# Modulation weights in 2 MiB pairs and a fourth slot for x's weights, in a hybrid RG-LRU and pooling block on eight cores

## The chip, the cores and the metric

The kernel runs on all 8 cores of one Trainium2 chip, each on its own 64 of the 512 positions. The metric is the device time of the slowest core in microseconds. Before the change it is 1113.86 us, the median of three runs (1112.56 to 1114.74).

## The reference

One layer, d_model 2048, 512 positions, 8 recurrent heads of 256 channels, all in float32:

```python
mod = silu(c) @ ada_w + ada_b                     # 2048 x 12288: sh1, sc1, gt1, sh2, sc2, gt2
h = rms_norm(x, norm_mix_g) * (1 + sc1) + sh1
x_rnn, g_rnn, x_pool, g_br = split(h @ w_in + b_in)
ya = rg_lru(causal_dwconv(x_rnn), ...) * gelu(g_rnn)      # 8 heads, a scan along the positions
yb = multiscale_pool(x_pool, ...)
merged = gate_a * (ya @ proj_a) + gate_b * (yb @ proj_b)
x = x + gt1 * (merged @ w_out)
h = rms_norm(x, norm_ffn_g) * (1 + sc2) + sh2
u_act, u_lin = split(causal_dwconv(h @ w_up))
x = x + gt2 * ((silu(u_act) * u_lin) @ w_down)
return rms_norm(x, final_g)
```

Only `mod` reads `ada_w`, 96 MiB of it. The blocks sc1 and sh1 are needed for the first `h`; the other eight are not needed before the heads are done.

## The kernel before, in words

Each core reads all the weights once, some 368 MB, in an order that `stream()` writes out (lines 140 to 157). The unit is a weight piece of 128 partitions x 2048 float32 (1 MiB). SP's queue issues every weight transfer, in that order, in `load` (line 523): it waits until the units that last lay in the destination have been used, and then issues. So one wait holds back all that stands behind it.

The raw weights lie in slots 0 to 10 of 1 MiB; `slots()` (line 166) gives each unit its slot. Modulation units (`ada`) take slots 0 to 6 in turn, with slot 10 as an eighth while the first four blocks are loaded; x's weights (`x`, and the first chunk `gr` 0) take slots 7, 8 and 9 in turn; the heads' gate weights (`g`, half a unit) take slot 10. From chunk `gr` 1 on, units come as pairs of 2 MiB with rows of 16384 bytes, through four pairs of slots (`PAIRS`, line 56); a pair waits for both units that last lay there. `single()` (line 160) says which units come alone: all of `ada`, `x`, `g`, `pw`, `gr` 0 and the last `dn`.

How a unit is used. `ada`: a block has 8 units of 256 rows; some are multiplied on TensorE (`unit_sum`, L629: units 2, 4 and 7 of the eight late blocks, units 1, 3, 4, 6 and 7 of the four early ones), the others on VectorE (`macs`, L1184 and L1181). The others, which are products in three parts: ScalarE rounds the raw unit into its high part (`high`, L875), VectorE takes the difference into its low part over the raw slot (`weight_low`, L1170), TensorE multiplies (L604 to L606, L610 to L612). So a slot is free when VectorE or TensorE is through with it.

Stages. First the four early blocks, with the norm of x. In the entrance to the heads, ScalarE makes the second half of `h` tile by tile (`h_half`, L892 and L896) and splits x's second half for head 1, `("x", 1, 1)`, in the middle of it; VectorE makes the tiles' low parts (`h_low`, L1163) and does rows of block 4 between them; TensorE's `window_half(0, 1)` follows the tiles. Then eight heads: in head h TensorE does the gates of head h - 1, x's product for head h + 1 and its units of block 4 + h; VectorE the convolution, the recurrence and its five units; ScalarE the splits and the activations. SP's order in a head is unit 0, x's second half for head h + 1, units 1 and 2, the gate weights, units 3 and 4, x's first half for head h + 2, units 5 to 7 (in head 1 the gate weights come after unit 4). Then come the chunks `gr`, `xp`, the gates and projections, `wo`, and the feed-forward part (`ua`, `ul`, `dn`), a stream of pairs with the same split.

Of the kernel before, what the change touches and what calls it, by code (L numbers as in the profile page):

```python
# [22 lines left out]
P = 128  # L23
SEQ, D, D_FF = 512, 2048, 5632
HEADS, TAPS, FFN_TAPS = 8, 4, 3
# [14 lines left out]
GROUPS = FT // QT  # L40
HC = D // HEADS
UNIT = QT * MC
LANE = EXT
AC = 1024
AT = UNIT // AC
AQ = NT // AT
# [4 lines left out]
SLOTS = 13  # L51
LATE_HI = 9
G_SLOT = LATE_HI + 1
ADA_SLOTS, X_SLOTS = (0, 1, 2, 3, 4, 5, 6), (7, 8, 9)
EARLY_HI = (LATE_HI + 2, LATE_HI + 3)
PAIRS = ((5, 6), (0, 1), (2, 3), (7, 8))
POOL_W_SLOT = 4
LATE_HI_ORDER = (LATE_HI, LATE_HI + 2, LATE_HI + 3, LATE_HI + 1)


# [28 lines left out]
BLOCKS = [m * 2 + q for q in range(2) for m in (SC1, SH1)]  # L89
EARLY = len(BLOCKS)  # L90
# [17 lines left out]
def chunks():  # L108

    c = [("gr", 0), ("gr", 1), ("xp", 0), ("xp", 1), ("gr", 2), ("gr", 3)]  # L110
    for n in range(NQ):
        c += [("gb", n), ("ga", n), ("pb", n), ("pa", n)]
    c += [("wo", n) for n in range(NQ)]
    for g in range(GROUPS):
        c += [("ua", g), ("ul", g)]
        if 0 < g < GROUPS - 2:
            c += [("dn", g - 1)]
        if g == GROUPS - 1:
            c += [("dn", g - 2)]
    return c + [("end", n) for n in range(NQ)]  # L120


def units_of(chunk):

    name, n = chunk
    if name == "end":
        return [("dn", GROUPS - 2, n), ("dn", GROUPS - 1, n)]
    own = [(name, n, k) for k in range(2 if name == "pb" else 4)]
    return [("pw", 0, 0)] + own if chunk == ("gb", 0) else own
# [10 lines left out]
def stream():  # L140


    s = []
    for i in range(EARLY):
        for q in range(AQ):
            s += [("ada", i, q)]
            if (i, q) in FIRST_HALVES:
                s += [FIRST_HALVES[i, q]]
    s += [("x", 0, 1)]
    for h in range(HEADS):  # L150
        ada = [("ada", i, q) for i, q in ada_of(h)]
        keys = period_keys(h)
        first = 5 if h == 1 else 3
        s += ada[:1] + keys[:1] + ada[1:first] + keys[1:2] + ada[first:5] + keys[2:3] + ada[5:] + keys[3:]
    for chunk in chunks()[1:]:
        s += units_of(chunk)
    return s


def single(key):  # L160

    name, n, k = key
    return key[:2] == ("gr", 0) or (name == "dn" and n >= GROUPS - 2) or name in ("ada", "x", "g", "pw")


def slots():

    units = stream()
    late_from = units.index(units_of(chunks()[1])[0])
    heads_from = units.index(("ada", EARLY, 0))
    raw, hi, loads, last = {}, {}, [0] * SLOTS, {}
    turns, pair = {"ada": 0, "x": 0, "late": 0, "hi": 0}, None

    def pick(ring, name):
        turns[name] += 1
        return ring[(turns[name] - 1) % len(ring)]

    for u, key in enumerate(units):
        late = u >= late_from
        if u == late_from:
            turns["hi"] = 0
        if late and key[0] != "pw":
            second = key[1] - (GROUPS - 2) if key[0] == "dn" and single(key) else key[2] % 2
            if not second:
                pair = pick(PAIRS, "late")
            slot = pair[second]
        elif key[0] == "pw":  # L190
            slot = POOL_W_SLOT
        elif key[0] == "g":
            slot = G_SLOT
        elif key[0] == "ada":
            slot = pick(ADA_SLOTS if u >= heads_from else ADA_SLOTS + (G_SLOT,), "ada")
        else:
            slot = pick(X_SLOTS, "x")
        if single(key):
            loads[slot] += 1
            raw[key] = slot, slot, loads[slot], (last.get(slot),)  # L200
        elif key[2] % 2 == 0:
            loads[slot] += 1
            raw[key] = slot, slot, loads[slot], (last.get(slot), last.get(pair[1]))
        else:
            raw[key] = slot, pair[0], loads[pair[0]], ()
        if key[0] == "g":
            hi[key] = slot, last.get(slot)
        last[slot] = key
        if key[0] not in ("ada", "g", "dn"):
            slot = pick(LATE_HI_ORDER if late else EARLY_HI, "hi")  # L210
            hi[key] = slot, last.get(slot)
            last[slot] = key
    return raw, hi
# [16 lines left out]
def build(nc):  # L230
    def dram(name, shape, kind="ExternalInput"):
        return nc.dram_tensor(name, shape, F32, kind=kind).ap()
# [5 lines left out]
    consts = dram("consts", [P, NCONST])  # L238
    gate_bias = dram("gate_bias", [EXT, NT, 2 * P])
    w_of = {  # L240
        "ada": dram("ada_w", [len(BLOCKS), AQ, P, UNIT]),
        "x": dram("w_x", [HEADS, 2, P, UNIT]),
        "g": dram("w_lru", [HEADS, 1, P, UNIT // 2]),
        "gr": dram("w_gr", [NQ, 2, P, 2 * UNIT]),
# [27 lines left out]
    with ctx:  # L272
# [7 lines left out]
        def at(name, shape, dt, offset):  # L280
            size = 4 * int(np.prod(shape[1:]))
            top[0] = max(top[0], offset + size)
            return nc.alloc_sbuf_tensor_at(name, shape, dt, offset=base + offset), offset + -(-size // 32) * 32


        raw, _ = at("raw", [P, LATE_HI + 2, UNIT], F32, 0)
# [164 lines left out]
        def used(key):  # L451

            name, a, b = key
            if name == "ada":
                return (pe_summed, pe_units.index((a, b)) + 1) if on_pe(a, b) else (mac, macs_before(a, b + 1))
            return unit_done, w_at[key] + 1

        def loaded(key, j=0):

            return (last_half_in, 16) if j else (raw_in[raw_at[key][1]], 16 * raw_at[key][2])  # L460
# [60 lines left out]
        @block.sync  # L521
        def _(sp):
            def load(key):
                slot, _, _, befores = raw_at[key]
                name, n, k = key
                for before in befores:
                    if before:
                        sp.wait_ge(*used(before))
                if single(key):
                    alone = w_of[name].shape[3] <= UNIT  # L530
                    w = w_of[name][n, k] if alone else w_of[name][n, k // 2, :, k % 2 * UNIT:(k % 2 + 1) * UNIT]
                    for j, half in enumerate(halves(key)):
                        sp.dma_start(raw[:, slot, half], w[:, half]).then_inc(loaded(key, j)[0], 16)
                elif k % 2 == 0:
                    sp.dma_start(raw[:, slot:slot + 2].rearrange("p a n -> p (a n)"), w_of[name][n, k // 2]
                                 ).then_inc(loaded(key)[0], 16)

            sp.dma_start(par[:], params).then_inc(params_in, 16)
            for q in range(NQ):
                qs = slice(q * QT, (q + 1) * QT)  # L540
                load(units[q])
                sp.dma_start(xT[:, qs], x_t[q]).then_inc(x_in[q], 16)
            sp.dma_start(const[:], consts).then_inc(consts_in, 16)
            for key in units[NQ:]:
                load(key)
                if key == ("gr", 2, 0):

                    sp.wait_ge(unit_done, w_at[("x", HEADS - 1, 1)] + 1)
                if key in (("gr", 3, 0), ("gr", 3, 2), ("gb", 0, 1), ("gb", 0, 3)):
                    n = (("gr", 3, 0), ("gr", 3, 2), ("gb", 0, 1), ("gb", 0, 3)).index(key)  # L550
                    sp.dma_start(gate_b_in[:, 4 * n:4 * n + 4], gate_bias[:, 4 * n:4 * n + 4]).then_inc(bias_in[n], 16)
                if key == ("gb", 0, 0):

                    sp.wait_ge(rec_kept, HEADS)
                    sp.dma_start(par_ffn[:], params_ffn).then_inc(ffn_in, 16)
                if key == ("gb", 1, 0):

                    sp.wait_ge(pooled_lo_made, len(WINDOWS))
                    sp.dma_start(x_own[:], x_own_t).then_inc(x_own_in, 16)
            for n in range(0, NQ, 2):  # L560
                sp.wait_ge(out_made, n + 1)
                sp.dma_start(out_t[:, n * QT:(n + 1) * QT], out_sb[:, n * QT:(n + 1) * QT]).then_inc(out_done, 16)
            sp.wait_ge(out_done, 16 * NQ)
# [1013 lines left out]
def blocks(w, cols, width, tiles):  # L1577

    w = np.asarray(w)[:, cols]
    k, n = w.shape  # L1580
    w = w.reshape(k // (tiles * P), tiles, P, n // width, width).transpose(3, 0, 2, 1, 4)
    return np.ascontiguousarray(w).reshape(n // width, k // (tiles * P), P, tiles * width)


def in_pairs(w):

    a, k, p, n = w.shape
    return np.ascontiguousarray(w.reshape(a, k // 2, 2, p, n).transpose(0, 1, 3, 2, 4)).reshape(a, k // 2, p, 2 * n)
# [65 lines left out]
```

## Time and profile before

| | us |
|---|---|
| median of the timed runs | 1113.86 |
| the profiled execution's own time | 1108.46 |
| its span, slowest core (0) | 1106.6 |
| spans of the eight cores | 1099.8 to 1106.6 |
| busy: TensorE / VectorE / ScalarE | 974.0 / 806.0 / 588.5 |
| SP's queue, share of 16 engines' span | 97.3% |

The table is read from the page's first and third parts. The profiled execution is one more run of the same program, and a few microseconds below the timed median; its span leaves out what lies before the first and behind the last instruction. A busy TensorE is not TensorE at its peak: matmuls overlap, and their ends are modelled.

### The profile page before, as it was taken

Reading aid. Unit: us, or ns where it says so; the run is one execution under the profiler, and the core shown is the slowest. Engines: PE = TensorE matmul, PEld = TensorE weight load, DVE = VectorE, ACT = ScalarE, POOL = GpSimd, SP = SyncE. Lnnn points to the kernel's source line nnn. Section 1 sums busy time; section 2 is a strip of 40 time slices with the busy share of each in tenths; the row PEclk is TensorE's granted clock in tenths of the full one; section 3 lists DMA queues with packets and bytes.
Section 4 is the critical chain, followed back from the end, with each engine's and each line's share of the span. In section 5 each row is a group of like instructions: output and inputs, shape, how many; then the busy total and the mean of one; then the engine's idle time right before and its main releaser. Section 6 shows DMA issues by size and latency. Waiting matters only on the chain.

```text
span 1106.6 us, 11057 instructions; the slowest of 8 cores (1099.8 to 1106.6 us)
## 1 busy us (share of the span) xinstructions
PE 974.0 (88%) x4312; PEld 572.5 (52%) x4312; DVE 806.0 (73%) x847; ACT 588.5 (53%) x541; POOL 4.7 (0%) x16
## 2 busy tenths in 40 slices
PE   4549689999999779999899989999898889888996
PEld 1116367777777446565555545554454445444542
DVE  3455389788898879977878888796567656756862
ACT  2131346665566778675666667674435443544631
POOL 0000000000000000000000000000000000000001
PEclk9759699999999889889999999999998899988999
DMA  9999999999999999989999999999999999999995
GB/s 293 345 345 335 339 341 340 283 342 344 338 337 337 337 346 323 335 320 337 344 336 349 348 344 332 339 338 341 349 342 341 349 340 337 349 343 342 349 341 182
DMA packets 37728, 369.37 MB, mean 334 GB/s; under 512 B 4108, under 2 KB 6060, under 8 KB 7468
## 3 DMA queue, kind: packets, MB, share of 16 engines
q1 hardware_dynamic: 37388, 368.40, 97.3%
q8 instruction: 34, 0.56, 0.2%
q14 instruction: 18, 0.15, 0.1%
q10 hardware_dynamic: 288, 0.26, 0.1%
HBM read 368.12 MB, written 0.52 MB: 333 GB/s over the span
## 4 chain that ended last, share of the span: by engine, by line
PE 51%; DMA 30%; DVE 9%; ACT 6%; issue 2%; SPq 1%; DVEq 0%; ACTq 0%
DMA raw<-w_ua 11%; PE ps L604 9%; PE ps L605 9%; PE ps L606 9%; DVE w_lo L1170 7%; DMA raw<-ada_w 7%; PE ps L610 7%; PE ps L612 6%; PE ps L611 6%; ACT w_hi L875 4%; DMA raw<-w_gb 4%; DMA raw<-w_gr 3%; PE ps L629 3%; DMA raw<-w_dn 2%; DMA raw<-w_pb 1%
## 5 line engine op out<-in xcount | busy, mean ns | idle before, releaser
L1170 DVE TENSOR_TENSOR w_lo<-raw,w_hi 128x2048 fp32r<-128x2048 f32 (+1 forms) x209 | 464.6, 2246 | 110.0 <-ACT w_hi L875 108.7
L875 ACT ACTIVATE w_hi<-raw 128x2048 fp32r<-128x2048 f32 (+1 forms) x209 | 385.2, 1874 | 225.4 <-DMA raw<-w_ua 74.6
L605 PE MATMUL ps<-w_hi,h_hi 128*67 128x512 f32 (+2 forms) x704 | 286.7, 407 | 0.0
L606 PE MATMUL ps<-w_lo,h_hi 128*67 128x512 f32 (+2 forms) x704 | 286.2, 407 | 0.0
L604 PE MATMUL ps<-w_hi,h_hi 128*67 128x512 f32 (+1 forms) x480 | 197.0, 410 | 45.3 <-DVE w_lo L1170 45.2
L1184 DVE SCALAR_TENSOR_TENSOR acc<-raw,cact,acc 128x1024 f32<-128x1024 f32 x92 | 118.0, 1283 | 52.0 <-DMA raw<-ada_w 50.3
L606 PEld LDWEIGHTS ps<-w_lo,h_hi 128*67 128x67 f32 (+2 forms) x704 | 100.8, 143 | 69.8 <-issue 8.4
L605 PEld LDWEIGHTS ps<-w_hi,h_hi 128*67 128x67 f32 (+2 forms) x704 | 101.1, 144 | 63.2 <-issue 7.4
L604 PEld LDWEIGHTS ps<-w_hi,h_hi 128*67 128x67 f32 (+1 forms) x480 | 68.4, 142 | 103.7 <-DVE w_lo L1170 60.4
L610 PE MATMUL ps<-h_hi,w_lo 128*128 128x512 f32 x256 | 104.4, 408 | 8.5 <-DVE h_lo L1163 4.8
L604 PE MATMUL ps<-w_hi,h_lo 128*66 128x512 f32 (+1 forms) x224 | 92.8, 414 | 13.2 <-DVE w_lo L1170 13.2
L611 PE MATMUL ps<-h_hi,w_hi 128*128 128x512 f32 x256 | 101.4, 396 | 0.0
L612 PE MATMUL ps<-h_lo,w_hi 128*128 128x512 f32 x256 | 101.3, 396 | 0.0
L753 PE MATMUL ps<-raw,uf 128*64 128x512 f32 x352 | 80.6, 599 | 2.7 <-DMA raw<-w_dn 2.7
L629 PE MATMUL ps<-raw,cact 128*32 128x512 f32 x352 | 53.8, 698 | 26.5 <-DMA raw<-ada_w 24.6
L610 PEld LDWEIGHTS ps<-h_hi,w_lo 128*128 128x128 f32 x256 | 49.1, 192 | 33.3 <-issue 12.6
L881 ACT ACTIVATE sums<-ps 128x512 f32<-128x512 f32 x12 | 7.2, 597 | 90.1 <-PE ps L637 90.1
L612 PEld LDWEIGHTS ps<-h_lo,w_hi 128*128 128x128 f32 x256 | 49.0, 192 | 10.8
L611 PEld LDWEIGHTS ps<-h_hi,w_hi 128*128 128x128 f32 x256 | 49.3, 192 | 9.6
L604 PEld LDWEIGHTS ps<-w_hi,h_lo 128*66 128x66 f32 (+1 forms) x224 | 32.6, 146 | 39.0 <-DVE w_lo L1170 17.0
L753 PEld LDWEIGHTS ps<-raw,uf 128*64 128x64 f32 x352 | 23.2, 136 | 45.8 <-issue 40.9
L1320 DVE TENSOR_TENSOR shift_b<-tap_sum,ps 128x4 f32<-128x4 f32 x22 | 3.4, 154 | 45.8 <-PE ps L772 45.8
(167 smaller groups left out, 781.3 us busy)
## 6 DMA issues: line engine op xcount, KB each, us to landing
raw<-ada_w SPq DMA_DIRECT2D x96, 1024.0 KB, 18.7
raw<-w_ua SPq DMA_DIRECT2D x22, 2048.0 KB, 13.5
raw<-w_ul SPq DMA_DIRECT2D x22, 2048.0 KB, 16.4
raw<-w_dn SPq DMA_DIRECT2D x18, 2048.0 KB, 12.9
raw<-w_x SPq DMA_DIRECT2D x16, 1024.0 KB, 17.1
raw<-w_gb SPq DMA_DIRECT2D x8, 2048.0 KB, 14.3
raw<-w_ga SPq DMA_DIRECT2D x8, 2048.0 KB, 15.0
raw<-w_pa SPq DMA_DIRECT2D x8, 2048.0 KB, 13.0
```

The source lines that it names most:

```text
L604: pe.matmul(out, a_lo, b_hi, start=start, stop=False)
L605: pe.matmul(out, a_hi, b_hi, start=False, stop=False)
L606: return pe.matmul(out, a_hi, b_lo, start=False, stop=stop)
L610: pe.matmul(out, w_l, b_hi, start=start, stop=False)
L611: pe.matmul(out, w_h, b_hi, start=False, stop=False)
L612: return pe.matmul(out, w_h, b_lo, start=False, stop=stop)
L629: mm = pe.matmul(ps[j * TILE:(j + 1) * TILE, ada_bank(i)], small["cact"][:, t:t + 1].broadcast_to([P, TILE]), w[:, j * MC:(j + 1) * MC], s ...
L753: mm = pe.matmul(ps[half, DOWN_BANK + n], uf[:, g % UFS, t], down_weights(key, t), start=g == 0 and t < 2, stop=g == GROUPS - 1 and t >= Q ...
L875: act.activation(hi, full, ACT.Copy).then_inc(hi_made, 1)
L881: act.activation(sums[:], ps[:, ada_bank(i)], ACT.Copy).then_inc(sums_kept, 1)
L1170: v.tensor_tensor(lo, full, hi.bitcast(F32), ALU.subtract).then_inc(lo_made, 1)
L1184: v.scalar_tensor_tensor(s, w, c, s, ALU.mult, ALU.add).then_inc(mac, 1)
```

## The change

The modulation weights of the eight late blocks (`ada`, blocks 4 to 11) come in pairs of units, 2 MiB with rows of 16384 bytes, from a tensor of their own, into the slot pairs (0,1), (2,3) and (4,5) in turn. A pair is issued at the place of its even unit, and waits for both units that last lay in its slots; its odd unit issues nothing. Slot 6 goes to x's ring, which is now 7, 8, 9, 6. The early blocks are as before. Pairs behind the heads go through (7,8), (4,5), (0,1), (2,3), and the pooling weights take slot 6.

```diff
-ADA_SLOTS, X_SLOTS = (0, 1, 2, 3, 4, 5, 6), (7, 8, 9)
+ADA_SLOTS, ADA_PAIRS, X_SLOTS = (0, 1, 2, 3, 4, 5, 6), ((0, 1), (2, 3), (4, 5)), (7, 8, 9, 6)
-PAIRS = ((5, 6), (0, 1), (2, 3), (7, 8))
-POOL_W_SLOT = 4
+PAIRS = ((7, 8), (4, 5), (0, 1), (2, 3))
+POOL_W_SLOT = 6
@@ single
-    return key[:2] == ("gr", 0) or (name == "dn" and n >= GROUPS - 2) or name in ("ada", "x", "g", "pw")
+    return key[:2] == ("gr", 0) or (name == "dn" and n >= GROUPS - 2) or name in ("x", "g", "pw") or (
+        name == "ada" and n < EARLY)
@@ slots
+        elif key[0] == "ada" and u >= heads_from:
+            if key[2] % 2 == 0:
+                ada_pair = pick(ADA_PAIRS, "ada_pair")
+            slot = ada_pair[key[2] % 2]
         elif key[0] == "ada":
-            slot = pick(ADA_SLOTS if u >= heads_from else ADA_SLOTS + (G_SLOT,), "ada")
+            slot = pick(ADA_SLOTS + (G_SLOT,), "ada")
...
-            raw[key] = slot, slot, loads[slot], (last.get(slot), last.get(pair[1]))
+            raw[key] = slot, slot, loads[slot], (last.get(slot), last.get(slot + 1))
         else:
-            raw[key] = slot, pair[0], loads[pair[0]], ()
+            raw[key] = slot, slot - 1, loads[slot - 1], ()
@@ load
-                    sp.dma_start(raw[:, slot:slot + 2].rearrange("p a n -> p (a n)"), w_of[name][n, k // 2]
-                                 ).then_inc(loaded(key)[0], 16)
+                    w = w_of["ada_late"][n - EARLY, k // 2] if name == "ada" else w_of[name][n, k // 2]
+                    sp.dma_start(raw[:, slot:slot + 2].rearrange("p a n -> p (a n)"), w).then_inc(loaded(key)[0], 16)
```

## Rows read from the trace of the kernel before

**Rows 1.** The page, part 3: queue, packets, MB, share of 16 engines.
```profile
q1 hardware_dynamic: 37388, 368.40, 97.3%
```
**Rows 2.** Stretches: us, busy us (instructions) by engine, granted clock, DMA share, GB/s.
```profile
48.00:128.00 80.00, 54.74 (x249) 26.54 (x249) 36.53 (x44) 15.45 (x22) 0.00 (x0) 0.71 1.00 340
...
240.00:366.00 126.00, 126.00 (x602) 92.89 (x601) 113.00 (x110) 77.26 (x89) 0.00 (x0) 1.00 1.00 339
413.00:445.00 32.00, 32.00 (x155) 20.99 (x154) 30.64 (x22) 27.32 (x32) 0.00 (x0) 1.00 0.96 326
...
800.00:1000.00 200.00, 177.50 (x748) 93.64 (x747) 129.86 (x151) 94.20 (x62) 0.00 (x0) 0.92 1.00 343
```
**Rows 3.** SP's own waits, 172 to 366 us: total, times, longest.
```profile
SPq L533 <- PE ps L612: 113.8, 11, 11.5
```
**Rows 4.** SP's timeline, one head: start, duration, instruction.
```profile
249.60 0.33 SPq L533 DMA_DIRECT2D raw<-w_x  x1
256.06 1.00 SPq L533 DMA_DIRECT2D raw<-ada_w  x2
268.44 0.33 SPq L533 DMA_DIRECT2D raw<-w_lru  x1
...
288.78 1.05 SPq L533 DMA_DIRECT2D raw<-ada_w  x2
```
**Rows 5.** Issues at 190.6 to 191.2 and at 203.0 us: KB, us to landing.
```profile
raw<-ada_w SPq DMA_DIRECT2D x2, 1024.0 KB, 11.8
...
raw<-w_lru SPq DMA_DIRECT2D x1, 512.0 KB, 4.7
```
**Rows 6.** ScalarE's, VectorE's, TensorE's timeline in that head: start, duration, [idle before, releaser].
```profile
266.66 1.92 ACT L875 ACTIVATE w_hi<-raw 128x2048 fp32r<-128x2048 f32 x1 [2.35 <-DMA raw<-w_x]
...
270.29 0.60 ACT L881 ACTIVATE sums<-ps 128x512 f32<-128x512 f32 x1 [1.71 <-PE ps L637]
...
269.54 2.60 DVE L1184 SCALAR_TENSOR_TENSOR acc<-raw,cact,acc 128x1024 f32<-128x1024 f32 x2 [2.30 <-DMA raw<-ada_w]
...
285.55 0.16 DVE L1195 TENSOR_TENSOR mod<-ps,par 128x8 f32<-128x8 f32 x1
...
287.66 1.06 PE L629 MATMUL ps<-raw,cact 128*32 128x512 f32 x8
```
**Rows 7.** SP's timeline at the entrance to the heads.
```profile
100.59 0.63 SPq L533 DMA_DIRECT2D raw<-w_x  x1
...
120.33 2.63 SPq L533 DMA_DIRECT2D raw<-ada_w  x2
```
**Rows 8.** Time to landing of the issue at 100.59 us.
```profile
raw<-w_x SPq DMA_DIRECT2D x1, 1024.0 KB, 26.5
```
**Rows 9.** ScalarE's timeline: the split of x's second half for head 1.
```profile
134.57 1.90 ACT L875 ACTIVATE w_hi<-raw 128x2048 fp32r<-128x2048 f32 x1
```
**Rows 10.** VectorE's timeline behind it.
```profile
137.73 0.69 DVE L1163 TENSOR_TENSOR h_lo<-xT,h_hi 128x512 fp32r<-128x512 f32 x1 [2.30 <-ACT h_hi L896]
...
144.19 1.28 DVE L1163 TENSOR_TENSOR h_lo<-xT,h_hi 128x512 fp32r<-128x512 f32 x2
```
**Rows 11.** TensorE's timeline: the two waits from 140 to 366 us.
```profile
144.93 0.50 PE L610 MATMUL ps<-h_hi,w_lo 128*128 128x512 f32 x1 [1.65 <-DVE h_lo L1163]
...
162.85 0.47 PE L610 MATMUL ps<-xr_hi,w_lo 128*128 128x512 f32 x1 [1.79 <-ACT xr L913]
```
**Rows 12.** Stretches behind these two waits (columns of rows 2).
```profile
144.93:149.00 4.07, 4.07 (x18) 3.36 (x19) 1.74 (x2) 0.94 (x2) 0.11 (x1) 1.00 0.98 344
162.85:166.85 4.00, 4.00 (x11) 3.13 (x12) 3.96 (x3) 1.31 (x1) 0.00 (x0) 0.57 0.96 354
```
**Rows 13.** ScalarE's timeline: the split of the last quarter of `gr` 0.
```profile
394.32 1.92 ACT L875 ACTIVATE w_hi<-raw 128x2048 fp32r<-128x2048 f32 x1 [7.71 <-DMA raw<-w_gr]
```
**Rows 14.** VectorE's timeline: the scan of head 6.
```profile
393.35 2.34 DVE L1268 TENSOR_TENSOR_SCAN var<-decay,inp 128x512 f32<-128x512 f32 x2
```
**Rows 15.** The chain that ended last, in order of time, near 445 us.
```profile
444.72 15.58 DMA raw<-w_gr
```

More of the change, by code:

```diff
@@ L174, in slots @@
     raw, hi, loads, last = {}, {}, [0] * SLOTS, {}
-    turns, pair = {"ada": 0, "x": 0, "late": 0, "hi": 0}, None
+    turns, pair, ada_pair = {"ada": 0, "ada_pair": 0, "x": 0, "late": 0, "hi": 0}, None, None
     def pick(ring, name):
@@ L240, in build @@
     w_of = {
-        "ada": dram("ada_w", [len(BLOCKS), AQ, P, UNIT]),
+        "ada": dram("ada_w", [EARLY, AQ, P, UNIT]),
+        "ada_late": dram("ada_late_w", [HEADS, AQ // 2, P, 2 * UNIT]),
         "x": dram("w_x", [HEADS, 2, P, UNIT]),
@@ L1610 @@
             b_in0[gates_at:].reshape(2, NQ, 2, 2 * P).transpose(1, 0, 2, 3).reshape(1, NT, 2 * P), (EXT, NT, 2 * P))),
-        "ada_w": np.ascontiguousarray(blocks(ada, slice(None), AC, AT)[BLOCKS]),
+        "ada_w": np.ascontiguousarray(blocks(ada, slice(None), AC, AT)[BLOCKS[:EARLY]]),
+        "ada_late_w": in_pairs(blocks(ada, slice(None), AC, AT)[BLOCKS[EARLY:]]),
         "w_x": blocks(w_in, slice(0, D), HC, NT // 2),
```

## The prediction

> **What bounds the kernel now.** I read the page first, then the busy time by stretch, SP's own waits, and last the engines' timelines at the places where the change bites. The page shows 368 MB through one queue that is busy 97.3% of the span [rows 1]: over the whole run the transfers bound. The stretches qualify that. From 240 to 366 us, inside the heads' stage, TensorE is busy for all 126.00 us at the full clock, while the queue is busy too [rows 2]. There SP waits, for most of its time, until a product on TensorE has freed a slot (113.8 us of waits for L612 alone) [rows 3]. So in the heads' stage TensorE sets the pace and the transfers follow; a head takes 288.78 - 256.06 = 32.72 us [rows 4]. Before about 128 us and after the heads' stage, the transfers set it.
>
> Times below are of the slowest core's profiled execution: span 1106.6 us, own time 1108.46 us, 5.4 us under the median of the timed runs, 1113.86 us. I make the sum on 1108.46 and carry the difference over to the median.
>
> **Part 1: fewer and longer rows.** 64 MiB of modulation weights come in 32 transfers of 2 MiB in place of 64 of 1 MiB. Rates: 340 GB/s from 48 to 128 us, where rows have 8192 bytes, 343 GB/s from 800 to 1000 us, where they have 16384 [rows 2]. So 1 MiB costs 3.08 us in a small transfer and 2 MiB cost 6.11 us: 0.06 us a pair, some 2 us over 32 pairs. TensorE is never idle in the heads' stage, so these 2 us buy nothing inside it; a head needs 4 x 6.11 + 2 x 3.08 + 1.54 = 32.1 us of transfers and lasts 32.72. They can only become a lead at its end. The 32 issue instructions that go cost SP 0.3 to 0.5 us each, and SP waits for slots anyway: nothing. The arithmetic, the reads of the slots and the bytes are the same.
>
> A transfer's fixed cost is hidden while others stand in line, and shows when the line is nearly dry: the 512 KB of a head's gate weights, issued at 203.0 us with under 1 us of work ahead (the two units issued at about 190.8 landed 11.8 us later in the middle), landed after 4.7 us [rows 5], though their bytes take 1.54; so up to 3 us is start and finish. The Trainium skill, "DMA: Bandwidth & Descriptors", section "Anatomy of one DMA — SWDGE (gpsimd) path", gives each transfer of that path a constant part of about 2.0 us beside its bytes; counted for each transfer removed that would be 32 x 2.0 = 64 us, while the two rates above allow about 2 us. That figure fits the dry line of rows 5 and not the full one. What it would give here is part of rival 2.
>
> **Part 2: when slots come free in steady state.** A pair waits for both units that last lay in its slots. Pair (0,1) of a head needs units 2 and 3 of the head before; unit 2 is TensorE's, and ends where SP now issues at 256.06 [rows 4]. Today unit 0 of that block went out some 16 us earlier, when unit 1 was done; only its unit 1 waits until 256.06. On the other side x's second half, which SP issues at 249.60 today [rows 4], now stands behind that pair. So in each head the line gets 2 + 1 MiB at phase 256.1, 2 MiB at about 262.6 (unit 4), the gates at 268.4 [rows 4], 2 + 1 MiB right behind, 2 MiB at about 272, and nothing until 288.8. With 32.1 us of work per 32.72 the line runs nearly dry just before each pair 0, and settles where the bubble is 0.6 us. I take 3.4 us of work still ahead there and 0.5 us of bubble (the line at 203.0 had under 1 us ahead and lost about 2). Then pair 0 lands at 256.1 + 3.9 + 6.1 = 266.1 and x's half at 269.2. ScalarE takes that half at 266.66 today, after a wait of 2.35 us, and 1.71 us more are free, as it idles that long behind it [rows 6]; 269.2 is 2.5 later, so it is late by 0.8 us. VectorE in return no longer waits 2.30 us for unit 1 [rows 6], since that lands with unit 0. TensorE takes VectorE's modulation, made at 285.55, only at 287.66 [rows 6]. Nothing reaches TensorE: 0 us a head. Bounds: 0 from the rows, and 1 us a head if the bubble were that of 203.0 each time (rival 3).
>
> **Part 3: the entrance of the heads' stage.** This is where I see the cost. SP's order is: x's half of head 0, unit 0 of block 4, x's half of head 1, unit 1, unit 2. x's half of head 0 was issued at 100.59 and landed 26.5 us later, at 127.1 [rows 7, 8]; unit 0 and x's half of head 1 follow in the full line, so the half is there at 127.1 + 3.1 + 3.1 = 133.3. With the change 2 MiB stand before it in place of 1: 127.1 + 6.1 + 3.1 = 136.3. (Its slot is now 6, so it waits for unit 6 of block 3, free by about 122.6, as SP issues unit 2, which waits for that unit today, before 123.0 [rows 7]; the line is still full, so that costs nothing.) ScalarE starts to split that half at 134.57 with no wait, in the middle of h's second half [rows 9]. Now it waits until 136.3: +1.7 us.
>
> Behind it on ScalarE stand the last tiles of h; VectorE has waited 2.30 us for the next of them, at 137.73, and from there to the h_lo at 144.19 runs with nearly no gap [rows 10]; TensorE starts at 144.93 after a wait of 1.65 for that h_lo, and from there to 366 waits only once, for 1.79 us, on a seed that follows its own product [rows 11]. So +1.7 us passes through to the whole heads' stage. Bounds: 1.1 and 2.3 by the rows (the queue's landings scatter by half a microsecond); nothing, if the half landed in time after all.
>
> TensorE's clock comes on top. Today the wait of 1.65 us at 144.93 leaves it at 1.00, the 2.4 GHz level; behind the wait of 1.79 at 162.85 it is 0.57 in the mean of 4.00 us, so the 1.2 GHz level for most of them [rows 12]. With the h tiles late, TensorE would catch up to them, stand still 1 to 1.5 us before tile 11, and some 2.6 us before tile 14. I expect the lower level there: 0.43 x 4.00 = +1.7 us (bounds 0 and 2.0). Nothing hides it: TensorE is on the path.
>
> **Part 4: the way out.** In phase (the shift of part 3 left out), pair 0 of the last block goes out at 354.2; its start is 3.9 us later; behind it come 35.2 us of transfers (four pairs, three single units, the gates) up to the last quarter of the first w_gr chunk: 393.3. Today ScalarE takes that quarter at 394.32, after 7.71 us of waiting [rows 13]. ScalarE gains up to 1.0 us, but next it needs the scan of head 6 on VectorE, which starts at 393.35 and takes 2.34 [rows 14]; that comes earlier too, but only by the 0.4 us that unit 6 of the last block leaves it, so 0.4 remain. Behind ScalarE and VectorE stands TensorE, which from 413 to 445 has no gap at all [rows 2] and so passes its shift to the issue at 444.72, whose landing is on the chain that ended last [rows 15]; behind it all is bound by the transfers at an unchanged rate. So -0.4 us, bounds 0 and -2.9 (if the line ran with only 2 us ahead at 354.2). The late pairs' new order gives each pair the same distance of four as before, and w_pool's slot is free in time: 0.
>
> **The sum.** 1108.46 + 1.7 + 1.7 - 0.4 = 1111.5 on the profiled execution, and +3.0 on the median: 1116.9 us, 0.27% slower. Its own range: x's half 1.1 to 2.3, the clock 1.2 to 2.0, the way out 0 to -1.0 give 1115.2 to 1118.2.
>
> **Rivals.**
> 1. The wait at the entrance comes, the lower clock doesn't: +1.3 us, 1115.2. For it: at 144.93 a wait of 1.65 us left the full level [rows 12]. Against: the new waits are longer than 1.79.
> 2. Other side: faster. The longer rows give the line a lead in the heads' stage, x's half comes in time, and the last quarter lands up to 2.9 us early; it decides where x's half lands before 134.6. VectorE and ScalarE hand 2.4 us of it on: 1111.4. For it: VectorE and ScalarE do wait for transfers in each head, 2.30 and 2.35 us [rows 6]. Against: the line is first in, first out, and 3 MiB after 127.1 can't land by 134.6 at 343 GB/s. If the constant part that the Trainium skill names were saved with each transfer, this rival would hold with the same cap, as TensorE bounds the stage.
> 3. The line runs dry in each head: a pair's wait for two units costs a start-up at each pair 0, x's half lands more than 3 us late and VectorE's modulation reaches TensorE late: 0.9 us a head over seven heads on top of part 3's 1.7, less what is absorbed: about +6, 1120. For it: the 4.7 us of rows 5. Against: the bubble shrinks as more work stands ahead, which each stretched head brings.
> 4. It does nothing: the rest.
>
> **How the numbers follow.** Forecast 0.42, rival 1 0.30, rival 2 0.14, rival 3 0.11, rival 4 0.03. Two runs of this kernel can be told apart from about 0.2%, 2.2 us. The forecast lies above that in four of five of its own cases (0.34), rival 3 always (0.11), together 0.45 and 0.02 of rival 1: slower 0.47. Rival 2 in most: faster 0.12. The rest, 0.41, within. The range takes in rival 2's value and rival 3's: 1111.4 to 1120.0.
>
> **What would show it.** Right: ScalarE's split at 134.6 shows a wait of 1 to 2.3 us for w_x; TensorE's product behind h_lo starts near 146.6; a granted clock near 0.57 in the 4 us behind that, where it is 1.00 today; heads still 32.7 us apart and TensorE busy throughout; the page's GB/s in the heads' stage unchanged; the issue now at 444.72 some 3 us later. Wrong: no wait there (rival 2); heads over 33 us apart with TensorE waiting for VectorE (rival 3); the clock at 1.00 behind the wait (rival 1).

## The result, and the profile after

After the change the kernel takes 1118.94 us (median of five runs, 1118.08 to 1120.65), beside 1112.56 us for the kernel before (five runs, 1110.23 to 1114.74). The ratio is 1.0068, with a 95% interval of 1.0054 to 1.0082: 0.68% slower, some 7.6 us, where +3.0 us was forecast. The direction was right, the forecast size less than half of the measured one. The median lies above the forecast's own range (1115.2 to 1118.2) and inside the wide one that takes in the rivals (up to 1120.0); but the forecast was made from 1113.86, the median of three of these five runs of the kernel before, and on that base the ratio gives some 1121.4, above both. Some executions of every version show a lower granted clock on one die and take some per cent longer: the ratios and their intervals leave them out, the medians beside them do not. The profiled execution took 1119.95 us; the slowest core is core 4 with a span of 1118.2 us (the eight lie between 1105.8 and 1118.2, those of before between 1099.8 and 1106.6).

First the page of the kernel after, from its parts 2, 3 and 6: the rate in 40 slices of 28 us, the queue, and two groups of transfers with KB and median time to landing.

```profile
GB/s 294 343 339 343 342 269 332 290 318 335 341 344 344 329 348 299 332 329 326 345 342 340 349 345 336 351 315 339 347 337 346 346 341 335 346 338 345 348 339 188
...
q1 hardware_dynamic: 32780, 368.40, 96.3%
...
raw<-ada_late_w SPq DMA_DIRECT2D x32, 2048.0 KB, 14.5
...
raw<-ada_w SPq DMA_DIRECT2D x32, 1024.0 KB, 23.3
```

The bytes are those of [rows 1], in 4608 fewer packets. The sixth slice, from 140 to 168 us, has 269 GB/s and stands out: the line of transfers was empty there for a while. Next the stretches of [rows 2], two of them at the new waits (same columns: us, busy us by engine with the number of instructions, granted clock, DMA share, GB/s), on core 4 of the kernel after:

```profile
48.00:128.00 80.00, 53.93 (x252) 26.61 (x252) 38.13 (x45) 14.83 (x20) 0.00 (x0) 0.73 1.00 343
138.00:166.00 28.00, 24.11 (x106) 17.04 (x105) 21.37 (x23) 15.75 (x21) 0.10 (x1) 0.98 0.79 271
240.00:366.00 126.00, 126.00 (x601) 92.47 (x601) 110.16 (x107) 76.89 (x89) 0.00 (x0) 1.00 0.99 337
413.00:445.00 32.00, 28.42 (x119) 18.03 (x120) 28.41 (x20) 29.21 (x31) 0.00 (x0) 0.86 0.88 307
800.00:1000.00 200.00, 175.87 (x723) 90.67 (x720) 128.33 (x159) 90.10 (x59) 0.00 (x0) 0.89 1.00 342
...
147.80:151.80 4.00, 4.00 (x18) 3.27 (x19) 1.71 (x2) 0.89 (x2) 0.10 (x1) 1.00 0.81 272
195.50:200.00 4.50, 4.31 (x14) 2.20 (x15) 4.46 (x4) 1.06 (x1) 0.00 (x0) 0.50 0.14 55
```

And the same stretch from 138 us in the kernel before (core 0):

```profile
138.00:166.00 28.00, 24.52 (x107) 17.61 (x106) 23.91 (x25) 13.38 (x19) 0.11 (x1) 0.95 1.01 341
```

From 240 to 366 us TensorE is still busy all the time at the full clock: the change costs nothing there. From 138 to 166 us the transfers fell from 341 to 271 GB/s, though, and at 195.5 the clock is at its lower level, 1.2 GHz. So the time went before 240 us. What was late is read from the engines' timelines on core 4 (start, duration, instruction, [idle before it, releaser]); ScalarE first, then VectorE, then TensorE:

```profile
137.39 1.91 ACT L881 ACTIVATE w_hi<-raw 128x2048 fp32r<-128x2048 f32 x1 [1.65 <-DMA raw<-w_x]
...
174.63 1.92 ACT L881 ACTIVATE w_hi<-raw 128x2048 fp32r<-128x2048 f32 x1 [9.07 <-DMA raw<-w_x]
...
188.99 1.06 ACT L881 ACTIVATE w_hi<-raw 128x1024 fp32r<-128x1024 f32 x1 [4.35 <-DMA raw<-w_lru]
...
191.97 1.23 DVE L1251 TENSOR_TENSOR xr_lo<-xr,xr_hi 128x1024 fp32r<-128x1024 f32 x1 [6.54 <-ACT xr_hi L926]
...
195.38 0.16 DVE L1201 TENSOR_TENSOR mod<-ps,par 128x8 f32<-128x8 f32 x1
...
147.76 0.50 PE L616 MATMUL ps<-h_hi,w_lo 128*128 128x512 f32 x1 [1.64 <-DVE h_lo L1169]
...
195.69 1.94 PE L635 MATMUL ps<-raw,cact 128*32 128x512 f32 x8 [4.87 <-DVE mod L1201]
```

The first row is the wait at the entrance that was forecast (on the eight cores 1.5 to 2.9 us, where [rows 9] has none). The chain below it was not: in head 1 the gate weights land at 188.99 us; ScalarE, whose split of them comes ahead of the split of xr, waits 4.35 us for them; VectorE waits 6.54 us for xr_hi, and behind two more steps makes block 5's modulation; and TensorE stands still 4.87 us for it. It is the only wait of TensorE's from 172 to 366 us, by its group:

```profile
PE ps L635 <- DVE mod L1201: 4.9, 1, 4.9
```

The kernel before has no such row in that stretch. Why the gate weights were late is seen in SP's timeline (core 4; x2 means two issues in that group, the duration takes in the wait between them) and in the chain that ended last, in order of time:

```profile
149.58 11.31 SPq L542 DMA_DIRECT2D raw<-ada_late_w  x2
160.94 0.42 SPq L539 DMA_DIRECT2D raw<-w_x  x1
165.35 7.58 SPq L542 DMA_DIRECT2D raw<-ada_late_w  x2
172.98 0.52 SPq L539 DMA_DIRECT2D raw<-w_lru  x1
```

```profile
159.20 1.30 DVE acc L1190
160.56 9.98 DMA raw<-ada_late_w
172.98 15.98 DMA raw<-w_lru
```

In the kernel before (core 0) the gate weights' issue, the time to its landing, and ScalarE's split of them, which waits for nothing:

```profile
170.23 0.33 SPq L533 DMA_DIRECT2D raw<-w_lru  x1
...
raw<-w_lru SPq DMA_DIRECT2D x1, 512.0 KB, 9.3
...
180.20 1.04 ACT L875 ACTIVATE w_hi<-raw 128x1024 fp32r<-128x1024 f32 x1
```

Pair 0 of block 5 goes into slots (2,3), so it waits for unit 3 of block 4, which is VectorE's (the step at 159.20), and goes out at 160.56 us. The transfer ahead of it had landed at 160.3: the line was empty. It took 9.98 us, where 2 MiB take 6.11 at 343 GB/s. In head 1, and in head 1 alone, `stream()` puts the gate weights behind unit 4 of the block (`first = 5 if h == 1`), and unit 4 now brings unit 5 with it, 3.1 us more ahead of them. They went out at 172.98, 2.75 us later than in the kernel before (170.23, core 0), but landed 9.5 us later (189.0, where it was 179.5).

Behind head 1 the heads are 32.7 us apart, as in [rows 4]; on core 4 their gate weights go out at 211.5, 244.2, 276.9, 309.6, 342.4 and 375.1 us.

To add it up evenly I take the mean over the eight cores of when the last head's gate weights go out: 365.3 us before, 372.9 after, +7.6. TensorE's wait behind the entrance (144.93 in [rows 11]) starts its product at 145.0 before and 147.2 after: +2.2. The waits of head 1 are 2.9 to 5.0 us, in the mean 4.0. The remaining 1.4 us are the clock: behind that wait it is 0.50 on core 4, which there is 0.50 x 4.50 = 2.3 us. Read off each core in the same way, the lower clock behind that wait costs 0 to 2.7 us, 1.7 in the mean, beside 0.2 in the mean behind the wait of 1.79 us in the kernel before. The mean span of the cores rose by 8.7 us (1104.5 to 1113.2), so about 1 us was added behind 375 us.

### The profile page after: what moved, and what is told of

It reads as the page before. It is cut to its first block, busy times and chain, and to the rows that moved or that the text cites. A ratio compares the mean times of both kernels' runs of the same rounds, so it can differ in the third digit from the quotient of the medians.

```text
span 1118.2 us, 11057 instructions; the slowest of 8 cores (1105.8 to 1118.2 us)
## 1 busy us (share of the span) xinstructions
PE 982.7 (88%) x4312; PEld 577.4 (52%) x4312; DVE 807.3 (72%) x847; ACT 587.4 (53%) x541; POOL 4.7 (0%) x16
## 4 chain that ended last, share of the span: by engine, by line
PE 50%; DMA 31%; DVE 10%; ACT 6%; issue 2%; SPq 1%; DVEq 0%; ACTq 0%
PE ps L610 10%; PE ps L612 10%; PE ps L611 10%; DMA raw<-w_ua 8%; DMA raw<-ada_w 7%; DVE w_lo L1176 7%; PE ps L616 5%; PE ps L618 5%; PE ps L617 5%; ACT w_hi L881 4%; DMA raw<-w_gr 4%; DMA raw<-w_gb 4%; PE ps L635 2%; DMA raw<-ada_late_w 2%; DMA raw<-w_dn 2%
## 5 line engine op out<-in xcount | busy, mean ns | idle before, releaser
L612 PE MATMUL ps<-w_lo,h_hi 128*67 128x512 f32 (+2 forms) x704 | 289.1, 411 | 0.0
L610 PE MATMUL ps<-w_hi,h_hi 128*67 128x512 f32 (+1 forms) x480 | 199.6, 416 | 40.7 <-DVE w_lo L1176 40.5
L610 PE MATMUL ps<-w_hi,h_lo 128*66 128x512 f32 (+1 forms) x224 | 92.5, 413 | 10.5 <-DVE w_lo L1176 10.4
L610 PEld LDWEIGHTS ps<-w_hi,h_lo 128*66 128x66 f32 (+1 forms) x224 | 32.7, 146 | 35.2 <-DVE w_lo L1176 13.3
```

Of the source, the lines that this page charges most:

```text
L610: pe.matmul(out, a_lo, b_hi, start=start, stop=False)
L612: return pe.matmul(out, a_hi, b_lo, start=False, stop=stop)
```

## The experiments

The theory that came out of this trace, theory A in the expectations: the change costs two waits, one at the entrance (x's second half for head 1 behind a pair) and one in head 1 (the gate weights behind a second pair, after a pair that went out into an empty line), and nothing else. Its rivals: one of the two alone makes the cost; the new slots and w_pool's place do; the 2 MiB transfers with 16384-byte rows do, by themselves. "Of before" below is the kernel before, run beside each experiment on the same chip.

**Head 1's gate weights ahead of its second pair.** On the kernel after:

```diff
-        first = 5 if h == 1 else 3
+        first = 3
```

> The changed kernel, with head 1's gate weights issued ahead of its units 4 and 5 (as in every other head) in place of behind that pair. Theory A (the loss is one stall: in head 1 the gate weights stand behind a 2 MiB pair, ScalarE splits them 4.4 us late, VectorE's modulation and TensorE follow 2.9 to 4.9 us late, and TensorE's clock drops behind that): the gates land near 182.5 us in place of 189.0, TensorE's wait near 193 to 196 us goes to under 1 us, and 3 to 6 us of the 6.4 come back: 1113 to 1116 us, still above the kernel before by the 1.7 to 2 us of the entrance. Theory B (the loss is spread, the line runs dry before each pair): under 1 us comes back, about 1118.

Measured: ratio to before 1.0024 (1.0002 to 1.0046), 1114.81 us beside 1112.08. The gate weights are waited for on no core; TensorE's wait near 193 us is gone (0.8 us on core 1, none of over 0.5 on the others). TensorE on core 0 now has only these two waits of over 1 us from 140 to 204 us, and ScalarE still waits at the entrance:

```profile
146.39 0.50 PE L616 MATMUL ps<-h_hi,w_lo 128*128 128x512 f32 x1 [1.65 <-DVE h_lo L1169]
164.29 0.47 PE L616 MATMUL ps<-xr_hi,w_lo 128*128 128x512 f32 x1 [1.79 <-ACT xr L919]
...
136.02 1.91 ACT L881 ACTIVATE w_hi<-raw 128x2048 fp32r<-128x2048 f32 x1 [1.07 <-DMA raw<-w_x]
...
180.57 1.05 ACT L881 ACTIVATE w_hi<-raw 128x1024 fp32r<-128x1024 f32 x1
```

So about two thirds of the cost (0.44 of 0.68%) hang on this one place in the order. Pair 0 of block 5 still went out into a line that was empty or had under half a microsecond left, and landed 8.1 to 10.1 us later; with the gate weights early, that alone cost TensorE nothing that the trace shows.

**x's second half for head 1 ahead of pair 0 of block 4.** On the kernel after:

```diff
-        s += ada[:1] + keys[:1] + ada[1:first] + keys[1:2] + ada[first:5] + keys[2:3] + ada[5:] + keys[3:]
+        s += (keys[:1] + ada[:1] if h == 0 else ada[:1] + keys[:1]) + ada[1:first] + keys[1:2] + ada[first:5] + keys[2:3] + ada[5:] + keys[3:]
```

> The changed kernel, with x's second half for head 1 issued ahead of the first pair of block 4 in place of behind it. Theory A: x's half lands before ScalarE wants it, TensorE's start behind the h_lo tiles moves from 147 back to 145 us, and the kernel gains those 2 us; the stall in head 1 stays: 1116 to 1117.5 us. Theory B (the entrance shift is absorbed later): no change, about 1119.

Measured: 1.0049 (1.003 to 1.0067), 1118.03 us. The split at the entrance waits on no core; head 1's chain is all there. Core 0, ScalarE's split at the entrance and the one of the gate weights, then TensorE's wait:

```profile
133.93 1.90 ACT L881 ACTIVATE w_hi<-raw 128x2048 fp32r<-128x2048 f32 x1
...
186.46 1.06 ACT L881 ACTIVATE w_hi<-raw 128x1024 fp32r<-128x1024 f32 x1 [3.88 <-DMA raw<-w_lru]
...
193.16 1.94 PE L635 MATMUL ps<-raw,cact 128*32 128x512 f32 x8 [4.63 <-DVE mod L1201]
```

The other half of the finding is in the line. Here pair 0 of block 5 did not go out into an empty line: on the eight cores the transfer ahead of it landed 1.2 to 2.0 us after its issue. Core 0, the two pairs' issues with the time to landing of the first, then the chain:

```profile
147.33 11.27 SPq L542 DMA_DIRECT2D raw<-ada_late_w  x2
...
raw<-ada_late_w SPq DMA_DIRECT2D x1, 2048.0 KB, 12.8
...
158.27 10.23 DMA raw<-ada_late_w
170.69 15.75 DMA raw<-w_lru
```

It took as long as in the kernel after (8.2 to 10.5 us, 9.3 in the mean, where that has 7.8 to 10.6 and 9.1), and TensorE's wait in head 1 is 2.5 to 4.9 us, in the mean 4.0, the same as there. So it isn't the empty line that makes the stall. Its size does go with the pair's time to landing, which had two values here as in the kernel after (see the last section).

The entrance alone is not the cost. What is left in the one and in the other, 0.24% and 0.49%, adds up to 0.73%, beside the 0.68% of the change.

**Both edits together.**

> The changed kernel with both of these orders. Theory A: both terms are gone and what is left of the change is the way out, so 1111 to 1114 us, within 0.2% of the kernel before, on either side. Theory B: 1117 to 1119.

Measured: 0.9994 (0.9973 to 1.0016), 1111.73 us. In the last set of runs (below) the same kernel gave 1.0022 (0.9979 to 1.0065). The last set by itself does not separate this kernel from the kernel after (there 1.0052, 1.0023 to 1.0082); the first value, beside the 1.0068 (1.0054 to 1.0082) of the change, does. Both intervals hold 1: the two places carry the cost as far as it can be measured, and the longer rows bring nothing that can be measured. In this trace ScalarE on core 0 still waits 9.20 us for x's half at 173.45, as long as in the kernel after, and TensorE does not stand still:

```profile
173.45 1.92 ACT L881 ACTIVATE w_hi<-raw 128x2048 fp32r<-128x2048 f32 x1 [9.20 <-DMA raw<-w_x]
...
183.37 1.05 ACT L881 ACTIVATE w_hi<-raw 128x1024 fp32r<-128x1024 f32 x1
```

So the 9.07 us at 174.63 in the kernel after, the longest wait in its heads' stage, cost nothing; the 4.35 us for the gate weights did.

**The new slots, w_pool's place and x's fourth slot alone.** The kernel after with each unit of the modulation weights as its own transfer of 1 MiB, at its own place in the order:

```diff
-    return key[:2] == ("gr", 0) or (name == "dn" and n >= GROUPS - 2) or name in ("x", "g", "pw") or (
-        name == "ada" and n < EARLY)
+    return key[:2] == ("gr", 0) or (name == "dn" and n >= GROUPS - 2) or name in ("ada", "x", "g", "pw")
```

> The changed kernel's slots (0 to 5 for the modulation units in turn, 7, 8, 9, 6 for x), but each modulation unit issued alone at its own place, 1 MiB with rows of 8192 bytes. Theory A (the size of what stands ahead of x's half and of the gates does the harm): x's half stands behind 1 MiB again and is in time, the gates stand behind unit 4 alone, no wait over 1 us on TensorE in the heads: within 0.2% of the kernel before. Theory C (the harm is six slots in place of seven for the modulation weights): slower by 3 us or more, about as the changed kernel.

Measured: 1.0004 (0.9986 to 1.0023), 1112.49 us. The slots cost nothing and bring nothing that can be measured.

**The pairs' order and waits, but two transfers of 1 MiB each.** On the kernel after:

```diff
+                elif name == "ada":
+                    if k % 2 == 0:
+                        for j in range(2):
+                            sp.dma_start(raw[:, slot + j], w_of["ada"][n, k + j]).then_inc(loaded((name, n, k + j))[0], 16)
```

> The changed kernel with its order, its slots and its pairs' waits, but each pair issued as two transfers of 1 MiB with rows of 8192 bytes, each telling of its own landing. Theory A (what stands ahead in the line decides, not the rows): x's half still lands behind 2 MiB, near 137 us, the gates of head 1 still behind units 4 and 5, near 186 to 189 us, TensorE's two shifts stay; slower than the kernel before by 0.35 to 0.7%. Theory D (the long rows, or waiting for both units of a pair to land, do the harm): back within 0.2% of the kernel before.

Measured: 1.0135 (1.0089 to 1.018), on a second chip, on which the kernel before took 1122.52 us and scattered widely. The ratio is above the expected one. The waits are those of the kernel after: 1.5 to 2.7 us for x's half, TensorE 3.2 to 5.5 us behind the gate weights (cores 0 to 5). So the trace spoke for the waits and the ratio for something more; as this stayed open, kernel and yardstick ran again side by side.

**The kernel after, the two transfers and both edits once more, in one set on the second chip.** The code is that of above, unaltered.

> The changed kernel once more, unaltered, as the measure for the two kernels that run beside it. By theory A (a wait at the entrance and one in head 1 behind the gate weights make the whole cost) its ratio to the kernel before stays what it was, 1.005 to 1.008, on this chip too, and the trace shows the two waits at the places where they were: ScalarE 1.5 to 2.9 us for x's half near 137, TensorE 2.9 to 5.0 us near 193 to 196. A rival, that the cost belongs to one chip, expects a ratio under 1.004 here.

> Each pair again as two transfers of 1 MiB with rows of 8192 bytes, in the changed kernel's order, slots and waits. Theory A: the waits stay and the ratio is that of the changed kernel beside it, plus up to 0.2% for the 8192-byte rows (32 pairs x 0.06 us = 2 us), so at most 0.3% above it. The rival (the two transfers have a cost of their own, seen as the 1.0135 of the first measurement against 1.0068): at least 0.5% above the changed kernel on the same chip.

> Head 1's gate weights ahead of its second pair and x's second half for head 1 ahead of pair (0,1) of block 4, as before. Theory A: the cost is gone, ratio 0.997 to 1.002. If the pairs' longer rows were worth something by themselves, it is under 0.999 with the whole interval.

Measured, beside 1117.52 us for the kernel before: the kernel after 1.0052 (1.0023 to 1.0082), the two transfers 1.0069 (1.0025 to 1.0114), both edits 1.0022 (0.9979 to 1.0065). The two transfers lie 0.17% above the kernel after, inside what the longer rows can be worth, and the intervals overlap. The excess of the first measurement did not come again; what made it stays open. In the kernel after, TensorE's wait in head 1 was 3.0 to 4.9 us on seven cores, as expected, and 1.1 on core 2; with two transfers it was 1.9 to 5.2. In the mean that is 3.6 and 3.4 us. TensorE's wait in head 1 with two transfers, cores 0 and 4:

```profile
192.87 1.06 PE L641 MATMUL ps<-raw,cact 128*32 128x512 f32 x8 [1.92 <-DVE mod L1207]
...
196.03 1.15 PE L641 MATMUL ps<-raw,cact 128*32 128x512 f32 x8 [3.26 <-DVE mod L1207]
```

On both of these cores the clock had been at its lower level behind the wait of 1.79 us before, so TensorE came later to a modulation that was just as late. So it isn't the size of the transfer: two small ones that wait for the same two slots and are issued at the same place give the same stall. Where both edits together should be under 0.999 if longer rows were worth something by themselves, neither set's interval is.

**The entrance's wait put into the kernel before.** Its single units, with x's second half for head 1 one unit later:

```diff
-        s += ada[:1] + keys[:1] + ada[1:first] + keys[1:2] + ada[first:5] + keys[2:3] + ada[5:] + keys[3:]
+        late = 2 if h == 0 else 1
+        s += ada[:late] + keys[:1] + ada[late:first] + keys[1:2] + ada[first:5] + keys[2:3] + ada[5:] + keys[3:]
```

> The kernel before, with x's second half for head 1 issued behind unit 1 of block 4 in place of ahead of it; nothing else. Theory A: it lands 3 us later, ScalarE waits 1.3 to 2.3 us for it, TensorE's start at 145 us and all the heads shift by as much, and the time grows by 1.5 to 2 us (0.1 to 0.2%). Theory B: the shift is absorbed in the heads, 0.

Measured: 1.0037 (0.9999 to 1.0075), in the set of the first two-transfer measurement. ScalarE waits 1.3 to 2.9 us, and there is no wait of TensorE's near 193. The value answers to the 0.24% of the entrance, but the interval touches 1: it shows the wait, and weakly its price.

**Late gate weights put into the kernel before.** In head 1 the gate weights and x's first half for head 3 come behind units 5 and 6:

```diff
+        if h == 1:
+            s += ada[:1] + keys[:1] + ada[1:7] + keys[1:3] + ada[7:]
+            continue
```

> The kernel before, with head 1's gate weights (and x's half behind them) issued behind units 5 and 6 too, so 2 MiB later; nothing else. Theory A: the gates land near 185.5 us in place of 179.5, ScalarE waits 3 to 5 us for them, TensorE waits 1 to 4 us for VectorE's modulation near 191 us and loses up to 1.8 us more to its clock: slower by 2 to 5 us (0.2 to 0.45%). Theory B: the lateness is made up by idle time of ScalarE and VectorE in the heads: 0.

Measured: 1.0049 (1.0004 to 1.0093), same set. No wait at the entrance; ScalarE waits 7.8 to 9.8 us for the gate weights, and TensorE stands still for 4.0 to 7.2 us near 195 to 198, both more than expected. Here core 0:

```profile
195.50 1.93 PE L632 MATMUL ps<-raw,cact 128*32 128x512 f32 x8 [5.76 <-DVE mod L1198]
```

A stall like that of the kernel after thus arises without pairs, from the position of the gate weights alone (here 2 MiB further back, there 1).

**x's half ahead of pair 0 in every head, and head 1's gates early.** An attempt at a version that beats both, on the kernel after:

```diff
-        first = 5 if h == 1 else 3
-        s += ada[:1] + keys[:1] + ada[1:first] + keys[1:2] + ada[first:5] + keys[2:3] + ada[5:] + keys[3:]
+        first = 3
+        s += keys[:1] + ada[:1] + ada[1:first] + keys[1:2] + ada[first:5] + keys[2:3] + ada[5:] + keys[3:]
```

> The changed kernel with head 1's gates as in the other heads, and x's second half issued ahead of pair 0 in every head. If theory A holds, both waits are gone and ScalarE's wait of 6.5 to 9 us for x's half in head 1 goes too, since it is in the line before pair 0 is issued; the line runs dry less, pair 0 lands some 1 us later, which VectorE can take. 1109.5 to 1112.5 us: no slower than the kernel before, and up to 0.2% faster if the last quarter of the first w_gr chunk lands earlier. Theory B (the pairs' waits leave the line dry whatever the order): as with both orders or worse.

Measured: 1.0016 (0.9992 to 1.0039). ScalarE's long wait for x's half in head 1 is gone (0 to 2.1 us), and TensorE pays for it: pair 0 comes later, VectorE's rows with it, and in several heads TensorE waits for the modulation, as here on core 4:

```profile
261.14 1.06 PE L635 MATMUL ps<-raw,cact 128*32 128x512 f32 x8 [1.48 <-DVE mod L1201]
```

No version here beats the kernel before.

## Why the prediction was half right

**What bounds (right).** TensorE sets the pace of the heads' stage and the queue that of the rest. With both stalls removed the longer rows bring nothing; the 2 us that Part 1 put inside the heads' stage were rightly counted as worthless.

**Part 2, "Nothing reaches TensorE: 0 us a head" (right for heads 2 to 7, wrong for head 1; this is the step that failed).** In steady state the picture is the forecast one: ScalarE's half of x lands at 278.90 on core 4, which in the phase of [rows 4] (8.5 us earlier) is 270.4, where 269.2 was worked out, and nothing reaches TensorE. It is closer than the forecast had it, though. ScalarE, VectorE and TensorE in that head of the kernel after:

```profile
278.90 1.92 ACT L881 ACTIVATE w_hi<-raw 128x2048 fp32r<-128x2048 f32 x1 [6.11 <-DMA raw<-w_x]
...
295.48 0.16 DVE L1201 TENSOR_TENSOR mod<-ps,par 128x8 f32<-128x8 f32 x1
...
296.13 1.06 PE L635 MATMUL ps<-raw,cact 128*32 128x512 f32 x8
```

The modulation is ready 0.65 us before it is taken; in [rows 6] it was 2.11. But Part 2 described each head by the order of heads 2 to 7. The kernel's description had the exception ("in head 1 the gate weights come after unit 4"), the line `first = 5 if h == 1` stands in the code, and I had no term for it. What failed is that missing term: in head 1 the gate weights stood behind three pairs and x's half, where in the other heads they stand behind two pairs and the half. It measured 4.0 us on TensorE in the mean, and the lower clock behind it.

Another term of Part 2 was off in head 1 and did not matter. Pair 0 went out at 160.56 with no work ahead of it, where I had taken 3.4 us for every head. But it landed 7.8 to 10.6 us after its issue, and Part 2's own terms give 3.9 + 6.1 = 10.0. The experiments bear this out: with the gate weights early the line was as empty and TensorE waited at most 0.8 us; with x's half early 1.2 to 2.0 us stood ahead of the pair and the stall was the same.

The later landing of the gate weights on core 4, 7.5 us (181.5 to 189.0), is 1.9 of the entrance, 3.1 for the extra MiB, and 2.5 that remain; 4.9 of it reached TensorE, 5.6 less the 0.7 us of slack. In the mean of the cores 1.9 us remain in the kernel after, and 2.0 in the one with x's half first. The pairs go out later than their units did, as each waits for two slots, and the line has a pause at pair 0; how the remainder divides between these two was not tried.

**Part 3, the entrance (right).** x's half was to land at 136.3 and to make ScalarE wait 1.1 to 2.3 us; on core 0 it came at 136.45 after a wait of 2.02, on the eight cores the wait is 1.5 to 2.9. TensorE was to start near 146.6, and did so at 146.8 on core 0 (147.2 in the mean, +2.2 where +1.7 was forecast).

**Part 3, the clock (wrong place).** The +1.7 us was put behind the entrance. The clock is 1.00 there on all eight cores (for core 4, the stretch from 147.80), so rival 1's condition held. The lower level came behind head 1's wait instead, worth 1.4 us in the mean; that the sum has a clock term of about the right size is luck. Two things failed. The waits were mis-sized: TensorE was to stand still some 2.6 us before the last tiles, and stood still 1.61 to 1.65 us on the eight cores, no longer than the 1.65 of [rows 11]; on six of the cores another 0.3 to 1.5 us went at an earlier tile. And the reading of [rows 12] failed: one core's row, 0.57 behind a wait of 1.79, was taken as what such a wait does. The other cores of the same trace have the same 1.79 us there and a clock of 1.00 on all seven (see the last section).

**Part 4, the way out (wrong, small).** -0.4 us was forecast. From the last head's gate weights to the last transfer of `gr` 3 (444.72 in [rows 15]) the mean of the cores is 78.6 us before and 79.6 after; in the other kernels with pairs it is 78.5 to 79.9. Nothing is given back; if anything 1.0 us is lost, within the scatter of these kernels. Behind that point the time is the same, 660.7 us in both.

**The sum.** Forecast 1.7 + 1.7 - 0.4 = 3.0. By the means over the cores: 2.2 (entrance) + 4.0 (head 1's wait, no term for it) + 1.4 (clock, behind that) + 1.0 (way out) = 8.7 us on the span, where the timed ratio says some 7.6.

**The rivals.** Rival 3 had what made the difference, VectorE's modulation late at TensorE, and a start-up that shows in an empty line, which by itself did not make it; its value (1120) was the nearest to the result. It had them recurring at 0.9 us a head; the stall came once, for 4.0 us in the mean, in the one head whose order is different. The empty line did come again, at pair 0 of block 6 on four cores, and no wait of TensorE's followed. Rival 2 (faster) fell as its own "against" said: the line is first in, first out. For the figure that it leaned on, the trace has the following. The pair issued at 160.56 into an empty line landed after 9.98 us, and after 7.8 to 10.6 on the eight cores (on two of them with 0.1 and 0.3 us still ahead), so 1.7 to 4.5 us beside the 6.11 of its bytes; the pairs behind it in the full line landed 6.3 us after the transfer ahead of each. The Trainium skill, "DMA: Bandwidth & Descriptors", section "Anatomy of one DMA — SWDGE (gpsimd) path", puts the constant part of a transfer of that path at about 2.0 us. On this kernel's queue, which is SP's, the trace has about as much at its lower end where the line is empty (1.7 us), and 0.2 where it is full.

## What to carry to other kernels

When small transfers become large ones in a first-in, first-out queue, go through every place where the order is irregular and ask of each small, urgent transfer (gate weights, an activation's operand) how many bytes now stand ahead of it and when the last slot that holds them up comes free; an average head says nothing about the one exception. Moving two entries of the order was enough to take the cost back, as far as it can be measured. And the longest wait in the profile (9 us for x's half) was free, while a wait half as long, with the modulation behind it, cost its length again on TensorE: follow a wait to the bounding engine before it is priced.

## What the runs showed of the hardware

**A wait of TensorE's near 1.8 us may or may not lower the clock.** I took every wait of TensorE's of over 0.9 us between 140 and 215 us in the profiled runs of both kernels and of the eleven experiments (without cores 6 and 7 of three of them, whose heads took 37.8 us with no wait), and read the granted clock of the 4.00 us behind each:

| TensorE's wait | how many | clock under 0.95 behind it |
|---|---|---|
| under 1.75 us | 107 | 0 |
| 1.79 to 1.80 us (same place in the code) | 98 | 19 |
| 1.87 to 2.49 us | 6 | 2 |
| 2.54 to 3.67 us | 17 | 14 |
| 4.38 us and more | 23 | 23 |

The same instruction behind the same 1.79 us kept the 2.4 GHz level in 79 cases of 98 and lost it for part of the stretch in 19. So a clock term behind such a wait is a chance (here one in five) and not a sum, and one core's row is no measure of it. The Trainium skill, "TensorE: Matmul & The Clock Gate", section "What's actually happening", calls the number of matmuls that a kernel runs at the lower clock "run-variable". These runs agree, and show it of whether the clock falls at all.

**At one place in the order a pair's time to landing has two sizes, at the next it has not.** On cores 0, 3, 5 and 6 of the kernel after, pair 0 of block 5 landed 7.8 to 8.3 us behind its issue, and TensorE's wait in head 1 was 2.9 to 3.4 us; on cores 1, 2, 4 and 7 it landed after 9.9 to 10.6, and the wait was 4.6 to 5.0. In the second profile of the same kernel it was 7.9 to 8.5 on four cores and 9.8 to 10.3 on the other four, in part other cores than before. With x's half first, where the line still had 1.2 to 2.0 us of work, it was 8.2 to 8.3 on four cores and 10.2 to 10.5 on four. But the next block's pair 0, which met an empty line on nine cores of the two profiles of the kernel after, took 8.9 to 10.5 us without a gap between. So two sizes are no rule for an empty line. What makes the difference of about 1.8 us was not tried.

**One chip differs from itself by nearly as much as the change costs.** The last two sets of experiments ran on the same chip, and over the runs that its ratios rest on the kernel before took 1121.94 us (median) in the one and 1115.01 in the other, 0.62% apart; on the chip of the first set it took 1111.46. Only ratios to runs of the same set are used above.
